# Branch product before gate product in the merge of three branches, and another order of the branches

## The edit

In each pair the branch product comes first and the gate product second. The branches come in the order 1, 2, 0 (neighbourhood, latent, pool) in place of 0, 1, 2. The list of jobs, the list of halves to be split, the list of chunks and the waits follow this order, so a branch chunk now stands ahead of its gate chunk. The points in the program at which halves are split are as before.

```diff
-MERGE = [(m, n) for c in range(2) for n in range(3) for m in range(4 * c, 4 * c + 4)]
+BRANCHES = (1, 2, 0)
+MERGE = [(m, n) for c in range(2) for n in BRANCHES for m in range(4 * c, 4 * c + 4)]
...
     for m, n in MERGE:
-        jobs += [("gate", m, n), ("branch", m, n)]
+        jobs += [("branch", m, n), ("gate", m, n)]
...
-HALVES += [(("gate", c, n), a, ("gate", 4 * c + 2 * a + 1, n)) for c in range(2) for n in range(3) for a in range(2)]
+HALVES += [(("gate", c, n), a, ("gate", 4 * c + 2 * a + 1, n)) for c in range(2) for n in BRANCHES for a in range(2)]
...
     for c in range(2):
-        for n in range(3):
-            chunks += [(("gate", c, n), None), (("branch", c, n), ("branch", 4 * c + 3, n))]
+        for n in BRANCHES:
+            chunks += [(("branch", c, n), ("branch", 4 * c + 3, n)), (("gate", c, n), None)]
...
-                await_job(act, ("gate", KD - 1, 2))
+                await_job(act, ("gate", KD - 1, BRANCHES[-1]))
...
                 for i, (m, n) in enumerate(MERGE):
                     ps = await_job(dve, ("branch", m, n))
                     await_read(dve, ("gate", m, n))
-                    out = mergedT[:, m, :] if n == 0 else prod[:, i % 2, :]
+                    out = mergedT[:, m, :] if n == BRANCHES[0] else prod[:, i % 2, :]
                     V.tensor_tensor(out, ps[:, MID:MID + T], sig[:, i % 2, :], ALU.mult)\
                         .then_inc(freed[PAIR_OF[("branch", m, n)]], 1)
-                    if n:
+                    if n != BRANCHES[0]:
                         await_read(dve, ("branch", m, n))
                         ins = V.tensor_tensor(mergedT[:, m, :], mergedT[:, m, :], prod[:, i % 2, :], ALU.add)
-                        if n == 2:
+                        if n == BRANCHES[-1]:
                             ins.then_inc(merged, 1)
...
                     if n == 0 and m == 0:
-                        pe.wait_ge(g_parts_ready, KD)
-                    channels_split(("gate", m, n), HALF_OF[(("gate", m // 4, n), m % 4 // 2)], m % 2 * P, by_channel)
-                    if n == 0 and m == 0:
                         await_read(pe, ("pool", NM - 1))
                     if n == 2 and m == 0:
                         pe.wait_ge(o_freed, 2 * NM)
                     channels(("branch", m, n), wb, (m % 4) * P, NM, yT[n], T, MID)
+                    if n == BRANCHES[0] and m == 0:
+                        pe.wait_ge(g_parts_ready, KD)
+                    channels_split(("gate", m, n), HALF_OF[(("gate", m // 4, n), m % 4 // 2)], m % 2 * P, by_channel)
```

More of the change, by code:

```diff
@@ L529, in _ @@
                             await_mod_stored(sp, n - 1)
-                            await_job(sp, ("gate", KD - 1, 2))
+                            await_job(sp, ("gate", KD - 1, BRANCHES[-1]))
                         for i in range(MT):
```

## What the kernel has to compute

```python
def merge_branches(y_pool, y_na, y_mla, g_logits, w_branch, w_out):
    B, T, _ = y_pool.shape
    ys = jnp.stack([y_pool, y_na.reshape(B, T, NA_WIDTH), y_mla.reshape(B, T, MLA_WIDTH)], axis=2)
    proj = jnp.einsum('btnc,ncd->btnd', ys, w_branch)
    gates = jax.nn.sigmoid(g_logits.reshape(B, T, N_BRANCHES, D_MODEL))
    return jnp.sum(gates * proj, axis=2) @ w_out
```

## Where the time went without the edit

| what | us |
|---|---|
| median of three runs | 2368.53 (2366.14 to 2369.09) |
| the profiled execution | 2362.73 |
| its span in the trace | 2360.9 |
| TensorE (PE) busy | 2124.0, 90% of the span |
| VectorE (DVE) busy | 797.6, 34% |
| ScalarE (ACT) busy | 552.4, 23% |
| PE busy within 560 to 690 us (merge, first layer) | 130.00 of 130.00 |
| PE busy within 690 to 825 us (merge, first layer) | 134.58 of 135.00 |

### Its profile

One profiled execution on the slowest core, in us unless ns is written; L12 is line 12 of the kernel. 1 busy time (PEld: TensorE's weight loads), 2 busy tenths in 40 slices (PEclk: granted clock), 3 DMA queues, 4 the chain that ended last, 5 costly groups with the idle time before them and its releaser, 6 DMA issues.

```text
span 2360.9 us, 30222 instructions
## 1 busy us (share of the span) xinstructions
PE 2124.0 (90%) x12316; PEld 1641.5 (70%) x12316; DVE 797.6 (34%) x1586; ACT 552.4 (23%) x873; POOL 220.3 (9%) x200
## 2 busy tenths in 40 slices
PE   4899899899999998899819989999999999979992
PEld 1797576677888844788619955766778887438882
DVE  2223554553222225111162145545522211351113
ACT  1311342343111011011151113414521110211113
POOL 0104301001000000100040061010000000000003
PEclk7899999999999999999959998999999999989996
DMA  9313701211221226999681142012122114179995
GB/s 348 118 64 66 239 23 37 72 54 72 83 78 54 100 106 224 339 354 357 236 286 64 65 103 90 1 36 72 54 74 105 54 54 165 50 254 357 354 357 201
DMA packets 179278, 343.51 MB, mean 146 GB/s; under 512 B 9212, under 2 KB 87436, under 8 KB 178828
## 3 DMA queue, kind: packets, MB, share of 16 engines
q1 hardware_dynamic: 151164, 266.16, 32.3%
q10 hardware_dynamic: 20224, 47.43, 6.0%
q0 software_dynamic: 7776, 28.32, 3.4%
HBM read 312.11 MB, written 41.30 MB: 150 GB/s over the span
## 4 chain that ended last, share of the span: by engine, by line
PE 82%; DVE 6%; DMA 4%; ACT 3%; issue 2%; ACTq 1%; SPq 1%; POOL 1%; POOLq 0%; DVEq 0%
PE pair L1362 69%; PE opair L1362 9%; PE pair L1408 4%; DMA ring<-in_w_mod 1%; DMA r<-mod_rows 1%; DMA hT<-in_w_mod 1%; DVE mid L934 1%; DMA r<-h_rows,ids 1%; DVE r L1206 1%; ACT r L793 1%; DVE r_r L1041 0%; ACTq L616 0%; DVE mid_r L876 0%; ACT ysT_r L620 0%; ACT hT L621 0%
## 5 line engine op out<-in xcount | busy, mean ns | idle before, releaser
L1362 PE MATMUL pair<-r_r,mid_r 128*128 128x320 f32 (+2 forms) x2688 | 478.7, 314 | 0.0
L1362 PEld LDWEIGHTS pair<-r_r,mid_r 128*128 128x128 f32 x2688 | 417.2, 189 | 9.3 <-issue 2.1
L1362 PE MATMUL pair<-r,ring 128*128 128x128 f32 (+1 forms) x2432 | 323.5, 294 | 2.6 <-DVE r L1202 2.6
L1362 PEld LDWEIGHTS pair<-r,ring 128*128 128x128 f32 x2432 | 299.4, 194 | 36.5 <-issue 15.3
L1362 PE MATMUL pair<-ring,hT 128*128 128x512 f32 (+1 forms) x640 | 231.2, 520 | 6.4 <-DVE hT L1057 3.6
L1408 PE MATMUL pair<-cst,mid 128*128 128x128 f32 x812 | 129.4, 297 | 99.1 <-DVE mid L888 67.6
L1408 PEld LDWEIGHTS pair<-cst,mid 128*128 128x128 f32 x812 | 99.4, 150 | 151.2 <-DVE mid L888 70.6
L1362 PEld LDWEIGHTS pair<-ring,hT 128*128 128x128 f32 x640 | 120.4, 190 | 109.7 <-issue 72.7
L1362 PE MATMUL pair<-r 64*128 64x320 f32 (+3 forms) x576 | 185.0, 458 | 7.1 <-issue 6.4
L1362 PE MATMUL pair<-ysT_r,mid_r 128*128 128x256 f32 (+1 forms) x768 | 170.4, 313 | 17.8 <-DVE mid_r L876 17.8
L1362 PE MATMUL opair<-mid,r 128*64 128x128 f32 x1280 | 168.0, 279 | 0.0
(11 more groups left out here) (222 smaller groups left out, 2138.7 us busy)
## 6 DMA issues: line engine op xcount, KB each, us to landing
ring<-in_w_mod SPq DMA_DIRECT2D x27, 2048.0 KB, 9.2
ring<-in_w_in SPq DMA_DIRECT2D x20, 2048.0 KB, 8.1
ring<-in_w_gate SPq DMA_DIRECT2D x34, 1024.0 KB, 7.1
ring<-in_w_up SPq DMA_DIRECT2D x34, 1024.0 KB, 12.1
ring<-in_w_down SPq DMA_DIRECT2D x34, 1024.0 KB, 10.8
expert_out<-r ACTq DMA_DIRECT2D x34, 512.0 KB, 7.4
ring<-in_w_branch SPq DMA_DIRECT2D x12, 1024.0 KB, 7.6
expert_out<-in_zeros SPq DMA_DIRECT2D x17, 512.0 KB, 12.5
```

The source lines that it names most:

```text
L1362: return nc.tensor.matmul(out, lhsT, rhs, start=first, stop=last, skip_group_check=True)
```

## Expected

The prediction took the merge to be bound by TensorE, with no idle time there. It added 136 us of stops and 22 us of lower clock to 2368.5 and took off 1, giving 2525 us, range 2500 to 2545.

## Timing with the edit

The edit cost 6.4% of the run time.

With the change the kernel takes 2519.98 us (median of four runs, 2515.98 to 2523.06) against 2367.34 us before: a ratio of 1.0644, 95% interval 1.0625 to 1.0662. It is slower by about 153 us. The profiled execution has a span of 2521.2 us, 160.3 us more than that of before (2360.9). That is more than the 153 us between the medians: the execution profiled after the change was the slowest of its four, and the one profiled before was faster than each of the four timed ones.

A forecast was written before the change was run, and what follows sets the result against it.

The forecast's parts named there:

- Ten stops of 13.6 us, 136 us: In the merge, TensorE waits 13.6 us for a late gate chunk, five of six chunks in two layers: 136 us lost.
- 22 us for the lower clock after the stops, 2.2 each: Behind each merge stop, the granted clock falls to 0.50 and an estimated 2.2 us is lost, 22 us in all.
- A net gain of 1 us from the start and the end of the merge: One branch product ahead of the split-input wait gains 1-2 us per layer; the sigmoid behind the last product takes most back.
- The sum: Whole kernel: 2368.5 + 136 + 22 - 1 = 2525 us.
- The strongest rival, that the chunk lands in time after all, for 2366 us: ScalarE is not held at the second pair; only the merge-start gain remains, about 2366 us; chance of within 0.2% 0.02.

## Afterwards

### Why the prediction was right

The forecast was 2525 us, made of 2368.5 for the kernel before, 136 for ten stops of TensorE, 22 for a lower clock behind them and minus 1 for the two ends of the merge; 2519.98 was measured. The main cause of the measured slowdown is that a late load meets a consumer that kept its place. With the branch chunk listed first, the next 2 MB of gate weights can be loaded only after the group's fourth branch product, while ScalarE, working strictly in order, wants to split them behind the second pair. ScalarE stops, the third sigmoid stays behind the split, no PSUM pair comes free for the fourth gate product, and TensorE stands for 13.1 to 13.3 us, ten times. Putting back only the order of the loads, with the products still branch first, gave 2364.74 us, the time of before on that chip (2364.92, ratio 1.0003); moving only the splits two pairs and one pair later, with the loads as late as in the change, gave 2377.97 us (ratio 1.0065).

- *Ten stops of 13.6 us, 136 us.* Right. Before, the gate product behind the fourth branch product started 4.06 us after it (593.31 to 597.37 us); in the first stop it starts 17.54 us after it (589.91 to 607.45), in the others 17.54 to 17.76. That is 13.5 us lost at the first, 135.6 at all ten. The pieces came out as they had been read from the trace of before: 0.1 us to issue the load, 7.7 to land, 1.9 for the high half of the split, 2.2 for the low half and 0.8 for the product that frees the buffer.
- *22 us for the lower clock after the stops, 2.2 each.* Right as a sum. The ten gate products behind the stops took 8.85 to 9.88 us instead of 7.43: 10.3 us per layer, 20.6 together. That the clock would fall was right, for the granted clock at every restart was 0.50, which is 1.2 GHz; an even price of 2.2 us was right only in the mean (2.06), for one stop cost 1.4 to 2.4. The Trainium skill describes this in "TensorE: Matmul & The Clock Gate", section "HAM oscillation — how this bites in real kernels": where matmuls wait for a transfer again and again, each next group begins on the throttled clock, so the price is paid every time. The trace agrees, with ten slow starts of ten, each behind a wait that held a transfer of 7.7 to 8.0 us.
- *A net gain of 1 us from the start and the end of the merge.* Wrong, though small. The step that failed was that the first branch product would run "ahead of the wait for the split inputs". TensorE's last wait ahead of the merge is not for these inputs, the last of which was ready at 548.0 us: it is for the PSUM pair that VectorE reads in `mod_rows_of` (L865), and it stands ahead of the pooling products, which come first in either order. In the changed kernel it is

```profile
551.01 4.64 PE L1363 MATMUL pair<-u_sb,wpool_sb 128*128 128x128 f32 x8 [5.33 <-DVE r L865]
```

  and in the kernel before it was 5.33 us as well:

```profile
547.55 4.63 PE L1362 MATMUL pair<-u_sb,wpool_sb 128*128 128x128 f32 x8 [5.33 <-DVE r L864]
```

  From the restart of the pooling products to the start of the second pair it took 15.8 us before (547.55 to 563.35) and 16.2 after (551.01 to 567.23). At the end, the wait for the last sum grew from 1.8 to 2.6 us per layer (3.6 and 5.2 us over two layers), before and after:

```profile
826.35 23.87 PE L1362 MATMUL pair<-ring,hT 128*128 128x512 f32 x55 [1.78 <-DVE hT L1057]
```

```profile
908.76 1.55 PE L1363 MATMUL pair<-ring,hT 128*128 128x512 f32 x3 [2.58 <-DVE hT L1058]
```

  From the start of the last pair to the output projection it took 13.5 us before (812.83 to 826.35) and 14.1 after (894.68 to 908.76). With 0.4 us at the start and 0.6 at the end, in two layers, the term is about 2 us lost, and not 1 us gained.
- *The sum.* From the restart of the pooling products to the output projection, the first layer took 278.8 us before (547.55 to 826.35) and 357.8 after (551.01 to 908.76), the second 278.9 and 358.0. That is 158 us, and 135.6 + 20.6 + 2 = 158 us of it is named above. The rest of the 160.3 us between the spans of these two executions lies outside the merge. Between the medians there are 153 us; which part of the sum is smaller in the other executions cannot be seen, since one of each kernel was profiled.
- *The strongest rival, that the chunk lands in time after all, for 2366 us.* It did not happen here: the split waited 22.88 us for the load at the first stop. Its time is about what the kernel shows when the gate chunk is listed first (2364.74 us).

### What to carry to other kernels

In a ring of buffers the order of the list also sets when each load may start, since a load waits for the entry one ring length ahead of it. When two kinds of entries swap places, look for the last reader of the entry that each load now follows, and compare that moment with the place at which the loaded data are first wanted, in the program order of the engine that wants them. An engine that works in order and stands at one late operand also holds back everything behind it, here the sigmoids that free TensorE's buffers; so a load that comes late can be repaired in large part by moving its consumer (13 us were left of 153), and one kept in its list position needs no repair.

### What the runs showed of the hardware

TensorE's ten waits were nearly equal (13.08 to 13.29 us), but the price of the lower clock behind them was not. In the first layer the gate products behind the five stops took 8.85, 9.37, 9.61, 9.76 and 9.88 us, in the second 8.90, 9.37, 9.65, 9.73 and 9.82: 1.4 us over the usual 7.43 at first, 2.4 at last. The price goes with the time for which the granted clock stayed at 0.50 after the restart: about 3.5 us behind the first stop, about 5.8 behind the fifth. It need not grow within a layer: in the one execution with branch first and the old order of the branches, whose waits were as long (13.05 to 13.31 us), the first layer's five took 9.99 to 10.03 us, with the clock at 0.50 for about 6.0 us, and the second layer's 9.44 to 9.84. What decides how long the clock stays low after a stop was not tested.

An idle time of 1.13 us (606.36 to 607.49), in the kernel with the later splits, left the clock as it was:

```profile
598.00:607.40 9.40, 8.36 (x44) 6.74 (x42) 3.08 (x2) 2.60 (x2) 0.00 (x0) 1.00 0.79 297
607.40:610.00 2.60, 2.51 (x17) 2.51 (x18) 0.04 (x1) 0.00 (x0) 0.00 (x0) 1.00 0.00 0
```

So the ten waits of 0.93 to 1.13 us cost 10.3 us of idle time, and nothing on top for a slow restart: the gate products behind them took 7.30 or 7.31 us.
